# Norm statistics one item later, a pool stage in twelve steps, one y in place and a later start of some loads

### What is the reference?

```python
for layer in range(2):
    x = x + 0.5 * swiglu(rmsnorm(x, g[0]), gate, up, down)          # FFN a
    h = rmsnorm(x, g[1])
    if layer % 2 == 0:   # sliding-window attention with sinks, gated short convolution
        mix = concat([att(q, k, v), gate_b * dwconv3(gate_c * hc)]) @ w_out
    else:                # per group of 256 channels: causal mean of 2, 4, 8, 16 rows, minus the row
        mix = einsum("blgc,gce->blge", meanpool(h) - h, pool_w) * scale
    x = x + mix
    x = x + 0.5 * swiglu(rmsnorm(x, g[2]), gate, up, down)          # FFN b
y = rmsnorm(x, final_gain)
```

### Which lines change?

The head of a staged FFN takes three weight tiles sub-tile by sub-tile in place of two, and a norm's broadcast comes after its item rather than in the middle of it. The mixer's projection and its output rows put statistics and broadcast one item later. The pool stage becomes one run of twelve steps, in which the z matmuls of a step follow the window sums of the next, over sub-tile boundaries too. The y of the first group's third sub-tile is written over x in place of into a staging buffer that the first sub-tile's y has used. At the opening the constants are loaded behind the first x, the second weight tile waits for that x, and cosines, sines, the mask and the copied caches wait for a late item of the first FFN; the next group's first x waits for an item as well, and its norms are spread over more items.

```diff
@@ staged
                 for si, s in enumerate(subs):
+                    if si > 0:
+                        q.pop()
...
-                        q.pop(4)
+                        q.pop(2)
                         evac(j, b, s)
-                        q.pop(4)
+                        q.pop(3)
@@ tail_hooks
-                return {(0, 0): ((), (one,)), (0, 1): ((two,), ())}
+                return {(0, 0): ((), (one,)), (0, 1): ((), (two,))}
@@ rows_out
-                        if i > 0 and j == 0:
+                        if i > 0 and j == (0 if presum else 1):
                             def end(p=nsubs[i - 1]):
-                                nxt.flush()
+                                nxt.flush(0 if presum else 1)
                                 nxt.stat(p)
@@ ffn
-            def ffn(g, lo, f, nxt, hooks, hs=None, JH=2, beside=None, before_down=None, ms=(6, 2)):
+            def ffn(g, lo, f, nxt, hooks, hs=None, JH=3, beside=None, before_down=None, ms=(6, 2)):
@@ mixer
-                    if ui == 1:
+                    if ui == 2:
                         norm.rb(norm.subs[2])
                         q.q += norm.hs(norm.subs[2])
...
-                rows_out(msubs, msubs, (4, 4), lambda m: w1024(wmo[m]), wfree, out, add, nxt, nxt.hs, jr=2)
+                rows_out(msubs, msubs, (4, 4), lambda m: w1024(wmo[m]), wfree, out, add, nxt, nxt.hs, jr=3)
@@ pool_stage (p_stage and z_stage take the sub-tile's number, else as before)
-                    for gi in range(5):
-                        if gi < 4:
-                            p_stage(gi)
-                            if gi > 0:
-                                norm.flush()
-                                nxt.flush()
-                            squares()
-                            if gi == 1 and si == 0:
-                                norm.stat(norm.subs[2])
-                            if gi == 2 and si > 0:
-                                nxt.stat(nxt.subs[si - 1])
-                            if gi == 2 and si == 0:
-                                norm.rb(norm.subs[2])
...
-                        if gi >= 1:
-                            z_stage(gi - 1)
-                        q.pop((0, 1, 5, 8, 3)[gi])
-                    if si != 0:
-                        q.pop()
+                prev = None
+                for si in range(3):
+                    for gi in range(4):
+                        p_stage(si, gi)
+                        if gi == 1 and si == 0:
+                            norm.flush()
+                            norm.stat(norm.subs[2])
+                        nxt.flush()
+                        squares()
+                        if gi == 2 and si > 0:
+                            nxt.stat(nxt.subs[si - 1])
+                        if gi == 3 and si == 0:
+                            norm.rb(norm.subs[2])
...
+                        if gi == 3 and si > 0:
+                            nxt.rb(nxt.subs[si - 1])
+                            q.q += nxt.hs(nxt.subs[si - 1])
+                        if prev is not None:
+                            z_stage(*prev)
+                        prev = (si, gi)
+                        q.pop((2, 2, 4, 8)[gi] if si < 2 else 99)
+                z_stage(*prev)
                 squares()
@@ out_ops
-                if g.i == 0:
-                    yt = ystg[s.idx % 2]
+                if g.i == 0 and s.idx < 2:
+                    yt = ystg[s.idx]
@@ opening and loads
+            load_x(GROUPS[0], 0, 4)
             dma("sp", cst.ap, cstd[:], [], [cst()], "cst")
-            load_x(GROUPS[0], 0, 4)
...
-            gate[2] = [X(s0, KC - 1)]
+            gate[1] = [X(s0, KC - 1)]
...
-                rd = [aT(2, slice(0, 400))]
+                rd = [aT(20, slice(0, 400))]
...
-                dma("sp", cosT.ap[:, 0:g.n], cosd[:, g.lo:g.lo + g.n], [], [cosT(slice(0, g.n))], "cos")
+                dma("sp", cosT.ap[:, 0:g.n], cosd[:, g.lo:g.lo + g.n], rd, [cosT(slice(0, g.n))], "cos")
...
-                    load_x(g1, 0)
+                    load_x(g1, 0, 1, [aT(0, slice(200, 300))])
...
-                    hooks = {(0, 0): ((last_stat,), (last_out,)), (0, 1): ((), (f1[0],)), (0, 2): ((f1[1],), ()),
-                             (0, 3): ((f1[2],), (f1[3], f2[0])), (0, 4): ((f2[1],), ()), (0, 5): ((f2[2],), (f2[3],))}
+                    hooks = {(0, 0): ((), (last_stat,)), (0, 1): ((), (last_out,)), (0, 2): ((), (f1[0],)), (0, 3): ((), (f1[1],)),
+                             (0, 4): ((f1[2],), (f1[3],)), (0, 5): ((), (f2[0],)), (1, 0): ((), (f2[1],)), (1, 1): ((), (f2[2],)),
+                             (1, 2): ((f2[3],), ())}
```

More of the change, by code:

```diff
@@ L1173, in squares @@
                     rows.clear()
[L1175 to L1182, removed]
-                        for kc in range(2):
[L1184 to L1208, removed]
-                    for gi in range(5):
-                        if gi < 4:
-                            p_stage(gi)
-                            if gi > 0:
-                                norm.flush()
-                                nxt.flush()
-                            squares()
-                            if gi == 1 and si == 0:
-                                norm.stat(norm.subs[2])
-                            if gi == 2 and si > 0:
-                                nxt.stat(nxt.subs[si - 1])
-                            if gi == 2 and si == 0:
-                                norm.rb(norm.subs[2])
-                                if g.i == 1:
-                                    q.q += sample_pool(g, subs[2], norm)
-                                    q.pop()
[L1226 to L1231, removed]
-                        if gi >= 1:
-                            z_stage(gi - 1)
-                        q.pop((0, 1, 5, 8, 3)[gi])
-                    if si != 0:
-                        q.pop()
@@ new lines, in pool_stage, with p_stage @@
+                pps = {}
+                def p_stage(si, gi):
+                    s = subs[si]
+                    n, np_ = s.n, min(s.c1, g.pend) - s.c0
+                    if gi == 0:
+                        pps[si] = ppT[cnt["pp"] % 2]
+                        cnt["pp"] += 1
+                    pp = pps[si]
+                    win = 2 << gi
+                    for kc in range(2):
+                        k = 2 * gi + kc
+                        pbk = gu[1 + cnt["pb"] % 3]
+                        cnt["pb"] += 1
+                        for i in range(win):
+                            mm(pbk(slice(0, np_)), Dg(gi, 0 if i == 0 else 1), H(k, s.c0 - i, s.c0 - i + np_), i == 0, i == win - 1)
+                        copy(pp(k, slice(0, np_)), pbk(slice(0, np_)), eng="act")
+                        if np_ < n:
+                            copy(pp(k, slice(np_, n)), spp(k), eng="act")
@@ new lines, in z_stage @@
+                def z_stage(si, gi):
+                    s = subs[si]
+                    n, pp = s.n, pps[si]
+                    for e_ in range(2):
+                        z = y_bank()
+                        for kc in range(2):
+                            mm(z(slice(0, n)), wp(gi * 2 + e_, kc), pp(2 * gi + kc, slice(0, n)), kc == 0, kc == 1)
+                        m = 2 * gi + e_
+                        stt(X(s, m), z(slice(0, n)), cs(C_PSC + m), X(s, m), ALU.mult, ALU.add)
+                        rows.append((m, s))
@@ new lines, in outs @@
+                def outs(s):
+                    e = g.pend
+                    r = norm.r(norm.subs[2], e - 15, e)
+                    out = [lambda k=k: stt(h1c(k), X(s, k, e - 15, e), cs(C_GAIN + gi_n * 8 + k), r, ALU.mult, ALU.mult)
+                           for k in range(KC)]
+                    out.append(lambda: dma("sp", poolpd[:, :, :], h1c.ap[:, :, :], [h1c()], [], "po", is_out=True))
+                    return out
+                prev = None
[11 more added lines that the diff above has]
+                            norm.rb(norm.subs[2])
+                            if g.i == 1:
+                                q.q += sample_pool(g, subs[2], norm)
+                                q.pop()
+                            q.q += norm.hs(norm.subs[2])
+                            if g.i == 1:
+                                q.q += outs(subs[2])
+                        if gi == 3 and si > 0:
[5 more added lines that the diff above has]
+                        q.pop((2, 2, 4, 8)[gi] if si < 2 else 99)
@@ L1365, in cossin @@
                     later()
-                dma("sp", cosT.ap[:, 0:g.n], cosd[:, g.lo:g.lo + g.n], [], [cosT(slice(0, g.n))], "cos")
-                dma("sp", sinT.ap[:, 0:g.n], sind[:, g.lo:g.lo + g.n], [], [sinT(slice(0, g.n))], "sin")
+                rd = [aT(20, slice(0, 400))]
+                dma("sp", cosT.ap[:, 0:g.n], cosd[:, g.lo:g.lo + g.n], rd, [cosT(slice(0, g.n))], "cos")
+                dma("sp", sinT.ap[:, 0:g.n], sind[:, g.lo:g.lo + g.n], rd, [sinT(slice(0, g.n))], "sin")
```

### What does the profiler show before the change?

How to read it: one execution, slowest core, us unless ns; L and a number is a source line. 1 busy time by engine, 2 the same in 40 slices (tenths; PEclk the granted TensorE clock), 3 DMA queues, 4 the chain that set the end, 5 groups by cost and what they waited for, 6 DMA issues and landing times.

```text
span 2479.6 us, 44427 instructions; the slowest of 8 cores (2471.1 to 2479.6 us)
## 1 busy us (share of the span) xinstructions
PE 2390.5 (96%) x16164; PEld 1528.0 (62%) x16164; DVE 902.2 (36%) x1872; ACT 589.3 (24%) x1428; POOL 288.1 (12%) x512
## 2 busy tenths in 40 slices
PE   6999999999999998999999999999999999989998
PEld 3555555666666665666666665556666666656665
DVE  3222587422242225322432238752224222362224
ACT  3111154211111213212221114431111111131111
POOL 0001142001000100001000113400000001020000
PEclk9999999999999999999999999999999999999999
DMA  9544332344434441444574443353443444414442
GB/s 207 109 69 74 60 48 47 66 77 76 71 60 85 73 74 27 68 78 72 112 154 72 66 73 57 50 77 69 71 69 66 70 71 73 71 34 75 69 71 73
DMA packets 69172, 184.92 MB, mean 75 GB/s; under 512 B 9600, under 2 KB 19136, under 8 KB 68800
## 3 DMA queue, kind: packets, MB, share of 16 engines
q0 software_dynamic: 53424, 157.18, 39.1%
q1 hardware_dynamic: 15536, 24.90, 3.6%
HBM read 329.25 MB, written 11.99 MB: 138 GB/s over the span
## 4 chain that ended last, share of the span: by engine, by line
PE 89%; DVE 6%; issue 2%; DMA 2%; ACT 1%; POOL 0%; DVEq 0%; SPq 0%; ACTq 0%; POOLq 0%
PE ps_gupair L360 68%; PE ps_bk L360 21%; DVE sb_hT L381 3%; DMA y_main<-sb_reg 1%; DVE sb_xs L381 1%; DMA sb_xs<-xin 1%; PE ps_bk L364 1%; ACT sb_sqr L408 0%; DVE sb_ovl L376 0%; DVE sb_st L986 0%; ACT sb_rp L408 0%; DVE sb_rp L376 0%; DVE sb_rp L381 0%; DVE sb_reg L381 0%; POOL sb_reg L1010 0%
## 5 line engine op out<-in xcount | busy, mean ns | idle before, releaser
L360 PE MATMUL ps_gupair<-sb_hT,sb_wring 128*128 128x384 bf16 (+4 forms) x8696 | 1341.5, 317 | 9.3 <-DVE sb_ovl L376 3.2
L360 PEld LDWEIGHTS ps_gupair<-sb_hT,sb_wring 128*128 128x128 bf16 x8696 | 852.4, 98 | 487.6 <-issue 22.7
L376 DVE TENSOR_TENSOR sb_ovl<-sb_rp,ps_gupair 128x384 bf16<-128x384 f32 (+4 forms) x536 | 282.7, 528 | 956.2 <-PE ps_gupair L360 947.6
L408 ACT ACTIVATE sb_rp<-ps_gupair 128x384 f32<-128x384 f32 (+4 forms) x528 | 247.9, 470 | 1007.2 <-PE ps_gupair L360 1005.1
L360 PE MATMUL ps_bk<-sb_ovl,sb_wring 128*128 128x384 bf16 (+4 forms) x2304 | 373.2, 316 | 2.6 <-DVE sb_xs L376 1.4
L360 PE MATMUL ps_gupair<-sb_ovl,sb_wring 128*128 128x384 bf16 (+4 forms) x2304 | 375.0, 316 | 0.0
L360 PEld LDWEIGHTS ps_bk<-sb_ovl,sb_wring 128*128 128x128 bf16 x2304 | 223.5, 98 | 126.6 <-issue 4.4
L360 PEld LDWEIGHTS ps_gupair<-sb_ovl,sb_wring 128*128 128x128 bf16 x2304 | 222.2, 98 | 119.6 <-issue 0.2
L328 POOL DMA_DIRECT2D sb_wring<-wgu x176 | 93.3, 531 | 1270.9 <-PE ps_gupair L360 1030.2
L408 ACT ACTIVATE sb_rp<-sb_xs 128x384 f32<-128x384 f32 (+4 forms) x192 | 96.4, 502 | 525.1 <-DVE sb_xs L381 525.0
L381 DVE SCALAR_TENSOR_TENSOR sb_hT<-sb_xs,sb_cst,ps_bk 128x384 bf16<-128x384 f32 (+4 forms) x280 | 145.1, 583 | 11.4 <-PE ps_bk L360 11.4
(11 more groups left out here) (115 smaller groups left out, 904.1 us busy)
## 6 DMA issues: line engine op xcount, KB each, us to landing
sb_wring<-wgu POOLq DMA_DIRECT2D x176, 512.0 KB, 6.2
sb_wring<-wd POOLq DMA_DIRECT2D x128, 352.0 KB, 4.8
sb_wring<-wmi POOLq DMA_DIRECT2D x46, 256.0 KB, 5.2
sb_wring<-wmo POOLq DMA_DIRECT2D x16, 256.0 KB, 4.9
sb_xs<-xin SPq DMA_DIRECT2D x4, 768.0 KB, 19.8
y_main<-sb_reg SPq DMA_DIRECT2D x2, 1536.0 KB, 18.8
y_main<-sb_xs SPq DMA_DIRECT2D x8, 384.0 KB, 2.4
sb_xs<-xin SPq DMA_DIRECT2D x4, 400.0 KB, 12.7
```

The lines of the kernel that those rows point to most:

```text
L360: OP("pe", lambda e: e.matmul(out.ap, lhsT=lhsT.ap, rhs=rhs.ap, start=start, stop=stop), [lhsT, rhs], [out])
L376: OP(eng, lambda e: e.tensor_tensor(out=out.ap, in0=a.ap, in1=b.ap, op=op), [a, b], [out])
L408: OP("act", lambda e: e.activation(out=out.ap, in_=in_.ap, func=func, **kw), rd, wr)
```

### How fast was the old version?

| | before |
|---|---|
| three runs | 2480.99, 2727.04, 2626.88 us |
| the profiled execution's own time | 2481.2 us |
| its span on the slowest core | 2479.6 us |
| TensorE busy | 2390.5 us (96%) |
| VectorE busy | 902.2 us (36%) |
| ScalarE busy | 589.3 us (24%) |
| mean granted TensorE clock by core | 0.992 to 0.994 |
| 0 to 25 us: TensorE busy, GB/s moved | 6.27 us, 223 |
| 930 to 1000 us (pool stage, first group): TensorE busy, granted clock | 60.25 us, 0.95 |
| 2200 to 2300 us (pool stage, second group, and behind it): TensorE busy, granted clock | 94.73 us, 0.97 |
| 2440 to 2480 us (end): TensorE busy, granted clock | 28.68 us, 0.89 |

### What was predicted before the run?

The prediction took TensorE to bound the kernel, with only its idle time movable. Terms 9 + 3.5 + 4 + 3.2 + 2 made about 22 us, taken as 18: 2462 us from 2481.2, range 2449 to 2475 us.

### Faster or slower?

Change in run time: -0.32%.

| | before | changed |
|---|---|---|
| time, median | 2479.52 us | 2471.60 us |
| ratio to before | | 0.9968, 95% interval 0.9958 to 0.9979 |
| profiled execution, span | 2479.6 us | 2468.8 us |
| TensorE busy | 2390.5 us | 2385.7 us |
| VectorE busy | 902.2 us | 901.3 us |

The medians are over twelve executions of each kernel; the ratio leaves out the disturbed ones among them, two of before and four of the changed kernel. The kernel is faster by 0.32%, about 8 us, where 18 were forecast; the measured time lies inside the forecast range, the gain well short of the forecast one.

What follows compares the result with a forecast made beforehand.

Steps and rivals of the forecast that it cites:

- waits that would reappear behind ScalarE's queue: Whole kernel: some removed waits come back behind ScalarE's queue, so about 22 us of summed gains is taken as 18.
- The pool stage, counted as 4 us: Pool stages: first z waits go, the wait at 974.75 us mostly moves to the next z; 2 us gained per stage.
- strongest way to no gain: Second weight tile comes after first use (3 us), y banks wait at pool boundaries (four times 2.5 us); ends near 2484 us.
- The reciprocals, counted as 9 us: FFN heads, projection, mixer's output rows, pool stage: one item between statistics and broadcast returns 9 of 13.4 us of waits.
- the mixer's rows, counted as 3.5 us: Mixer's output rows: squares flushed an item later save 3 to 4 us of the squares' waits, entered as 3.5.
- The y in place, counted as 3.2 us: First group's third y, written in place, no longer waits for the first y's store; gives 3.2 us.
- The opening, counted as 2 us: Opening: weights and constants leave the way of x, 3.6 us at 223 GB/s, of which 2 us are counted.

### Why was the prediction too high?

The prediction added up about 22 us from five terms, took 4 us off for waits that would reappear behind ScalarE's queue, and forecast 18 us. (18 us less than its 2481.2 us is 2463 us, not the 2462 us that it wrote; and the recorded waits sum to 57.7 us, where it said about 55.) The time fell by 7.9 us.

**The main cause.** In this kernel the norms and the pool's updates share VectorE, which takes its instructions in order, and eight normalized rows of 384 columns are queued in one piece of 4.28 us. What TensorE needs next, a z added to x or a reciprocal, waits behind that piece wherever TensorE's own wait is put in the program. The change moved TensorE's waits by a step or an item and left the piece whole: the waits for squares and reciprocals fell by 11.7 and 7.3 us, those for updated x rose from 4.2 to 15.8 us. With the same work and only the order of VectorE's queue in the pool stages changed, so that at most three of these products stand ahead of an update (but for eight that the stage before leaves at the start), the kernel took 2448.81 us in place of 2471.60. A reciprocal whose input is ready at 701.93 us starts at 705.40, when the eight products are through. The Trainium skill, PSUM — Partial Sum Buffer, section Engine vs sequencer instructions, calls VectorE's queue strictly first in, first out; this trace agrees, by these two times.

**The pool stage, counted as 4 us, cost about 2 us.** This is the step that failed. The change strings the pool's work into one run of twelve steps. The prediction saw that eight products still stand ahead of the last z of a sub-tile and that a wait would move there, but took it at the old size and counted the other waits as gained. The old waits of the first pool stage were 1.9 us for the reciprocal, 1.7 for squares, 1.7 for updated x and 0.9 for a copy, 6.2 us; the new ones are 7.3 us for updated x and the same 0.9. Over both pool stages and the FFN parts behind them, the recorded waits on the slowest core rose from 17.4 to 20.5 us. With the old pool stage in the otherwise changed kernel the time was 2468.02 us in place of 2471.60, and the span averaged over the cores 2464.7 us in place of 2467.0. The prediction had described this wait, as its strongest way to no gain, with 2.5 us at each of four pool boundaries, but kept it out of the sum. The 4 us that it took off stood for another engine: the waits reappeared behind VectorE's queue, not ScalarE's.

**What the clock adds.** No term of the sum had it. Behind a wait of 2.83 us the granted clock fell to the lower of its two levels, 1.2 GHz, and sixteen matmuls took 4.44 us in place of 2.77. The Trainium skill, TensorE: Matmul & The Clock Gate, part 1, says that the slow state is the default and that activity releases it; the trace agrees in so far as this slow stretch lies behind idle time. Not every core pays it: all eight had the same 7.3 us of waits for updated x in the first pool stage of the changed kernel, but it took 49.49 us on the slowest core, at a mean granted clock of 0.93, and 46.13 us on core 0, at 1.00. With the products in portions the stretches at half clock are gone there on seven of eight cores. This is why the portions saved 20 us in the pool stages and the FFN parts behind them, where the recorded waits that they removed on the slowest cores sum to about 12. A saving elsewhere was lost there as well: with the reciprocal put ahead of eight products in one FFN pair, the gate-and-up parts of that pair were 3.2 and 1.3 us shorter, the pool's recorded waits for updated x were unchanged, the clock of its first stage was 0.90 on the slowest core, and the time stayed at 2472.26 us. Why the clock fell oftener in that run was not settled.

**The reciprocals, counted as 9 us, and the mixer's rows, counted as 3.5 us, were too high together.** The first was to come from an item put between a norm's statistics and its broadcast, the second from squares that are summed an item later. The waits for the reciprocal fell by 7.3 us, not 9: in the third FFN an item later still left 2.1 and 1.1 us, because the reciprocal, not the matmul behind it, was late. As time, the gate-and-up parts of the second and third FFN gave 0.95 and 3.5 us and the two mixers with their output rows 1.8 and 2.0 us: 8.3 us in all. In the mixers the waits for squares went, 3.2 us as forecast, but those for updated x in the output rows grew from 1.4 to 3.4 us. In the first mixer's projection the wait of 1.73 us for a reciprocal went, and waits for VectorE's rope products grew from 1.7 to 2.9 us. These edits were not tried alone; the gains are read by stage.

**The y in place, counted as 3.2 us, was the size of the worst cores.** The wait for a late product, behind the store of the first y, was 3.2 and 3.0 us on the two slowest cores of before, 1.8 us on two others and absent on four. The gate-and-up part of the second group's first FFN took 171.0 to 175.7 us by core before and takes 171.7 to 171.8 us on every core after: 4.0 us less on the slowest core, 1.5 us less in the median. It was not tried alone; other edits act in that part too.

**The opening, counted as 2 us, was sized about right by itself.** x lands 4 us earlier, and the first FFN then takes longer; weights arrive late there (2.74 us of waiting on the slowest core, 0.6 us on another), as the prediction had feared in its way to no gain. The old opening put back cost 3.3 us, and 2.5 us in the kernel with portions; as spans averaged over the cores 3.1 and 2.9 us. That opening and first FFN together are hardly shorter than before (0.3 us in the median, none on the average) must come from other edits in that FFN: with the old opening it still takes 184.93 us, against 183.45 before. Those edits (shorter portions of the queue, later loads) were not separated.

Summed by stages and averaged over the cores: 8.6 us less in the FFN parts and mixers, 1.5 less from y, 0.3 more in the opening with the first FFN, 2.1 more in the pool stages with the FFN parts behind them; 7.7 us less, where 22 were added up. The average span fell by 7.6 us, the measured time of the slowest core by 7.9 us.

### What carries over to other kernels?

Where TensorE waits for a small result of an in-order engine, look at what that engine does just before it: moving the wait on TensorE's side is of little use while a long piece of other work stands ahead of the result. Put what frees a PSUM bank or ends a norm ahead of bulk work, and hand out the bulk in portions no longer than the matmuls that cover them (here three products, 1.66 us, under sixteen matmuls, 2.77 us). When waits are moved, add up all waits before and after: here 57.7 us became 56.0 us under other names. And to sum a change up by stages, average each stage over the cores; medians of stages gave 10 us here where the cores on average gained 7.6.

### What did the runs show of the hardware?

The price of a wait was not the wait alone: in the gate-and-up part of the third FFN the cores of one kernel (the one with the products in portions) took either 158.88 or 160.55 us for the same 1056 matmuls with the same wait of 2.1 us, and the granted clock had fallen where it was 160.55. In the first pool stage of the changed kernel, with the same 7.3 us of waits for updated x, TensorE took 46.13 us on a core with a mean granted clock of 1.00 and 49.49 us on one with 0.93. Removing about 12 us of waits in the pool stages and the gate-and-up parts behind them shortened these stretches by 20 us.
